# One decoder layer on eight cores: an activation table fetched earlier, two transposes and a modulation re-ordered, short V projections out of the finishing, the last attention head beside two convolution chunks

## The diff under test

Five edits. (1) A one-column Ln on ScalarE is emitted ahead of the last down projection of the own feed-forward. (2) The last mixer norm is modulated 18 us after its transposes are emitted instead of 8 (in the program's own reckoning of TensorE time), in three portions instead of one. (3) In the first pair the turn of own V is emitted right behind the last V projection, ahead of Q and K. (4) A V projection of 128 columns or fewer (the halo of group 0) doesn't advance the finishing of Q and K. (5) The attention of the last two pairs is no longer forced to its end ahead of, and within, the first convolution chunk: the last pair is forced to its end after the second one. For that the mask tables, the first chunk's accumulator and the load of one gate matrix change places.

```diff
--- before.py
+++ after.py
@@ -531,7 +531,7 @@
         def rest(self, acol, scol, post, dst, hurry):
             for c in range(KC):
                 m = modulated(dst[:, c, :], dst[:, c, :], c, acol, scol, "dve")
-                if c in (2, 5) and not hurry:
+                if c in (2, 5):
                     yield 1.0
             if post is not None:
                 yield 3.0
@@ -603,7 +603,7 @@
             tt(out=wd[:, j, :], in0=wd[:, j, :], in1=gtrows[:, gi, :], op=ALU.mult)
             yield 2.5
 
-    def ffn(passes, pre, post, head=None, flip=0, gates=None, each=None, late=None):
+    def ffn(passes, pre, post, head=None, flip=0, gates=None, each=None, late=None, last=None):
 
         seq = []
         for pi, (w, gi) in enumerate(passes):
@@ -677,6 +677,8 @@
                     L.finish(ups[units[i + 1].p])
                 pre(units[i + 1])
                 gu(units[i + 1], [0])
+            elif last is not None:
+                last()
             if u.tg == 0 and u.p in downs:
                 L.finish(downs[u.p])
             down(u, each if u.p == len(seq) - 1 else None)
@@ -749,7 +751,7 @@
             n2[0, tg] = Norm("n2", 1.5, tg, xn_a, 1, 16, 24, mid, put, hss[tg % 2], False, 15.0, before)
         else:
             P.op("pool", "dma_start", out=x1s_d[:, 4 * tg:4 * tg + 4, :], in_=xbuf[:, 4 * tg:4 * tg + 4, :], chan=("x1s", tg))
-            n2[1, tg] = Norm("n2", 0.0 if tg == 3 else 1.5, tg, xn_c[tg % 2], 3, 16, 24, None, None, None, tg == 3, 8.0 if tg == 3 else 11.0)
+            n2[1, tg] = Norm("n2", 0.0 if tg == 3 else 1.5, tg, xn_c[tg % 2], 3, 16, 24, None, None, None, tg == 3, 18.0 if tg == 3 else 11.0)
 
     h2h = C[:].rearrange("p (b k t) -> p b k t", b=4, k=KC)
 
@@ -788,7 +790,10 @@
         if u.pi == 1 and u.tg == 0:
             ring_load()
 
-    ffn([(f1, 0), (f1, 0)], pre, post_all, None, 0, gates)
+    def log_table():
+        act(out=xch[:, 2:3], in_=cols[:, 57:58], func=AF.Ln)
+
+    ffn([(f1, 0), (f1, 0)], pre, post_all, None, 0, gates, last=log_table)
 
     oc = [A[:, 8192 + tb * 6144:8192 + (tb + 1) * 6144] for tb in range(4)]
     oT = [o[:, 0:2048].rearrange("p (h t) -> p h t", h=4) for o in oc]
@@ -804,7 +809,8 @@
     sqb = [Dw[:, 11264 + i * 512:11264 + (i + 1) * 512] for i in range(2)]
     rrb = [Dw[:, 9216 + i * 1024:9216 + (i + 1) * 1024].bitcast(F32) for i in range(2)]
     tt(out=qk[:, 2:3], in0=qk[:, 0:1], in1=qk[:, 1:2], op=ALU.mult)
-    MT = {key: E[:, o:o + 512] for key, o in (((2, 2), 0), ((1, 1), 512), ((1, 0), 1024), ((0, 1), 6176), ((0, 0), 6688))}
+    MT = {key: E[:, o:o + 512] for key, o in (((2, 2), 0), ((1, 1), 6176), ((1, 0), 6688))}
+    MT.update({key: Dw[:, o:o + 512] for key, o in (((0, 1), 23552), ((0, 0), 24064))})
 
     def mask_tables():
 
@@ -867,8 +873,9 @@
                     else:
                         tt(out=dst, in0=shape(pss[pb][:, 0:ncols]), in1=shape(rr[:, 0:ncols]), op=ALU.mult)
                 return put
-        flush()
-        fins[0] = new
+        if kind != "v" or ncols > 128:
+            flush()
+            fins[0] = new
 
     def flush():
         puts = fins[1:]
@@ -981,8 +988,7 @@
                 ring_load()
                 ring_load()
             seq = [own(kind, tb) for tb in (0, 1, 2) for kind in "vqk"] + [halo(kind, x) for x in hg for kind in "vk"]
-            seq += [lambda: v_turn(0, NH[g], Vb), rest] + [own(kind, 3) for kind in "vqk"]
-            seq += [lambda: v_turn(16, 16, Vb)]
+            seq += [lambda: v_turn(0, NH[g], Vb), rest, own("v", 3), lambda: v_turn(16, 16, Vb), own("q", 3), own("k", 3)]
         else:
             seq = []
             for tb in range(4):
@@ -1010,10 +1016,10 @@
 
     wg_all = C[:].rearrange("p (o k n) -> p o k n", o=2, k=KC)
     wide_load(wg_all[:, 0], win_d[:, 7680:8704], "wga")
-    wide_load(wg_all[:, 1], win_d[:, 8704:9728], "wgc")
     xc = E[:, 0:4128].bitcast(F32).rearrange("p (n q) -> p n q", n=16)
     ctmp = [E[:, 4128 + i * 1024:4128 + (i + 1) * 1024].bitcast(F32) for i in range(2)]
-    caccs = [A[:, i * 4096:(i + 1) * 4096].bitcast(F32).rearrange("p (n q) -> p n q", n=16) for i in range(2)]
+    caccs = [ap.bitcast(F32).rearrange("p (n q) -> p n q", n=16)
+             for ap in [C[:, 8192:12288]] + [A[:, (fc % 2) * 4096:(fc % 2 + 1) * 4096] for fc in range(1, KC)]]
     cctr = [0]
 
     def conv_uc(fc, s):
@@ -1041,7 +1047,7 @@
 
     def conv_taps(fc, tb):
 
-        ca = caccs[fc % 2]
+        ca = caccs[fc]
         w0, w1, w2 = cw[:, fc, 0:1], cw[:, fc, 1:2], cw[:, fc, 2:3]
         a, b = ((0, 6), (6, 10), (10, 14), (14, 16))[tb]
         ts(out=ca[:, a:b, :], in0=xc[:, a:b, 1:129], scalar1=w2, scalar2=None, op0=ALU.mult)
@@ -1062,10 +1068,9 @@
             L.tick()
 
     n_att = len(order)
-    L.finish(atts[n_att - 2])
     for fc in range(KC):
         conv_uc(fc, (n_att + fc) % 3)
-        if fc == 0:
+        if fc == 1:
             L.finish(atts[n_att - 1])
             wab = Dw[:, 12288:16384].rearrange("p (h n) -> p h n", h=4)
             wcb = Dw[:, 16384:24576].rearrange("p (k n) -> p k n", k=KC)
@@ -1074,6 +1079,8 @@
         if fc >= 1:
             conv_b(fc - 1, (n_att + fc - 1) % 3)
             ring_load()
+            if fc == 1:
+                wide_load(wg_all[:, 1], win_d[:, 8704:9728], "wgc")
     for tb in range(4):
         conv_taps(KC - 1, tb)
     conv_b(KC - 1, (n_att + KC - 1) % 3)
```

## The computation

```python
# D=1024, D_FF=2816, 3 groups x 4 heads x 128; (window, dilation) = (128,1), (512,4), (2048,16)
h = modulate(rms_norm(x, norm_ffn1), sh1, sc1)
x = x + 0.5 * gt1 * swiglu(h, ffn1_w_gate, ffn1_w_up, ffn1_w_down)
h = modulate(rms_norm(x, norm_mix), sh2, sc2)
q, k, v, u, b_gate, c_gate, g_attn, g_conv = split(h @ w_in)
q = rms_norm(q, q_norm); k = rms_norm(k, k_norm)          # per head, over 128
for g, (window, dilation) in enumerate(DILATED_CONFIGS):   # keys at 0, d, .., window back
    o_g, lse_g = dilated_band_attention(q[g], k[g], v[g], window, dilation)
y_attn = merge_by_denominator(o_g, lse_g) @ w_attn_branch
y_conv = (b_gate * causal_conv3(c_gate * u)) @ w_conv_branch
x = x + gt2 * ((sigmoid(g_attn) * y_attn + sigmoid(g_conv) * y_conv) @ w_out)
x = x + 0.5 * gt3 * swiglu(modulate(rms_norm(x, norm_ffn2), sh3, sc3), ffn2_...)
```

## Where the time went without the edit

| | before |
|---|---|
| device time, median of 3 runs | 2414.03 us (2408.94 to 2418.44) |
| the profiled execution, its own time | 2409.29 us |
| its span on the slowest core | 2407.7 us (all cores: 2389.7 to 2407.7 us) |
| TensorE matmul busy | 2270.4 us, 94% of the span |
| VectorE, ScalarE, GpSimd busy | 46%, 25%, 21% |
| chain of waits that ended last | PE 84%, DMA 6%, ACT 2%, DVE 2% |
| mean granted TensorE clock of that core | 0.978 |

### Its profile

How to read it: one execution, slowest core, us unless ns; L and a number is a source line. 1 busy time by engine, 2 the same in 40 slices (tenths; PEclk the granted TensorE clock), 3 DMA queues, 4 the chain that set the end, 5 groups by cost and what they waited for, 6 DMA issues and landing times.

```text
span 2407.7 us, 32141 instructions; the slowest of 8 cores (2389.7 to 2407.7 us)
## 1 busy us (share of the span) xinstructions
PE 2270.4 (94%) x11524; PEld 1051.0 (44%) x11524; DVE 1098.9 (46%) x1876; ACT 609.0 (25%) x1044; POOL 513.8 (21%) x612
## 2 busy tenths in 40 slices
PE   3999999987999999989999999999999979999999
PEld 1444444433444444434444544444444434434444
DVE  1264544455534444454444444666434434454444
ACT  2501111132010111245676665211122211111110
POOL 2300201134201220133544535210011221020100
PEclk8999999999999999999999999999999989999999
DMA  9932713359536651474242535831111442150302
GB/s 184 169 47 36 100 23 53 53 145 205 85 48 87 88 93 48 101 145 59 33 47 37 56 40 78 117 37 26 49 48 49 105 80 27 14 83 10 53 36 105
DMA packets 260586, 174.48 MB, mean 72 GB/s; under 512 B 172112, under 2 KB 239824, under 8 KB 258512
## 3 DMA queue, kind: packets, MB, share of 16 engines
q0 software_dynamic: 152336, 135.82, 34.9%
q1 hardware_dynamic: 108096, 36.62, 8.0%
HBM read 221.56 MB, written 20.97 MB: 101 GB/s over the span
## 4 chain that ended last, share of the span: by engine, by line
PE 84%; DMA 6%; ACT 2%; issue 2%; DVE 2%; POOL 2%; SPq 1%; another core or an unknown queue 0%; DVEq 0%; ACTq 0%; POOLq 0%
PE ps L214 84%; DMA Dw<-ffn_w_gate 2%; DMA C<-C 1%; SPq L214 1%; ACT Dw L214 1%; ACT C L214 1%; DMA A<-xo 1%; POOL C L214 1%; DMA B<-C 1%; DVE A L214 1%; DMA B<-B 1%; DMA B<-Dw 0%; POOL rstd L214 0%; ACT A L214 0%; DMA A<-Dw 0%
## 5 line engine op out<-in xcount | busy, mean ns | idle before, releaser
L214 PE MATMUL ps<-B,Dw 128*128 128x512 bf16 x6144 | 1391.8, 384 | 40.5 <-DVE E L214 20.2
L214 PEld LDWEIGHTS ps<-B,Dw 128*128 128x128 bf16 x6144 | 600.7, 99 | 759.1 <-issue 83.4
L214 DVE TENSOR_TENSOR A<-ps,A 128x512 f32<-128x512 f32 (+2 forms) x768 | 480.5, 644 | 184.1 <-PE ps L214 177.4
L214 ACT ACTIVATE E<-ps 128x512 f32<-128x512 f32 x296 | 176.2, 596 | 1316.6 <-PE ps L214 1276.3
L214 PE MATMUL ps<-Dw,E 128*128 128x512 bf16 x2048 | 467.8, 380 | 29.1 <-DVE A L214 27.1
L214 DVE TENSOR_TENSOR E<-ps,E 128x512 bf16<-128x512 f32 (+1 forms) x288 | 199.0, 691 | 649.1 <-PE ps L214 642.0
L214 PEld LDWEIGHTS ps<-Dw,E 128*128 128x128 bf16 x2048 | 195.4, 98 | 285.0 <-issue 62.4
L214 ACT ACTIVATE Dw<-ps 128x512 bf16<-128x512 f32 (+2 forms) x280 | 163.3, 588 | 259.9 <-PE ps L214 256.7
L214 POOL DMA_DIRECT2D Dw<-ffn_w_gate x70 | 51.6, 737 | 451.6 <-PE ps L214 451.6
L214 POOL TENSOR_TENSOR Dw<-Dw,E 128x512 bf16<-128x512 bf16 x96 | 110.7, 1153 | 142.9 <-ACT Dw L214 142.7
L214 PE MATMUL ps<-B,C 128*128 128x512 bf16 x512 | 121.0, 379 | 0.0
(11 more groups left out here) (88 smaller groups left out, 1086.8 us busy)
## 6 DMA issues: line engine op xcount, KB each, us to landing
Dw<-ffn_w_down POOLq DMA_DIRECT2D x66, 256.0 KB, 10.5
Dw<-w_in POOLq DMA_DIRECT2D x60, 256.0 KB, 5.8
Dw<-ffn_w_gate POOLq DMA_DIRECT2D x56, 256.0 KB, 8.6
Dw<-ffn_w_up POOLq DMA_DIRECT2D x56, 256.0 KB, 10.5
C<-w_ada POOLq DMA_DIRECT2D x24, 512.0 KB, 8.1
A<-xo POOLq DMA_DIRECT2D x4, 2048.0 KB, 11.3
x1s<-A POOLq DMA_DIRECT2D x4, 2048.0 KB, 7.2
A<-x1s POOLq DMA_DIRECT2D x4, 2048.0 KB, 8.7
```

Of the source, the lines that this page charges most:

```text
L214: ins = getattr(engine, name)(*a, **kw)
```

## Timing with the edit

Run time went down by 0.58%.

The changed kernel took 2398.77 us (median of 5 runs, 2396.24 to 2400.44) against 2410.51 us for the kernel before (median of 5). The ratio is 0.9942, with a 95% interval of 0.9924 to 0.996: faster by 0.6%. The profiled execution's slowest core took 2397.2 us (core 4), and the eight cores 2380.5 to 2397.2 us, where they took 2389.7 to 2407.7 us before. Their mean went from 2399.8 to 2388.8 us. A few executions of these kernels are slower by over 5%, with one die at a mean granted clock of 0.85 to 0.93; all medians and ratios here are of the others.

A forecast was written before the change was run, and what follows sets the result against it. The prediction took TensorE to bound the kernel, with gains where it stands still and then runs at a lower clock. Its terms, 1.3 + 5.6 + 6 + 5 = 18 us, gave 2396 us, range 2383 to 2410 us.

The forecast's parts named there:

- the Ln table: First pair: loading the Ln table took 1.28 us; ahead of time it costs nothing, so 1.3 us are saved.
- the late modulation: Last norm, first pair: modulated after its transposes land, the 4.08 us TensorE wait and some 1.5 us slow matmuls go: 5.6 us.
- the group 0 ends: Where group 0 pairs end: half of TensorE's 2.43 us wait and part of the slow clock go, 2 us at each of three.
- the last pair: End of attention, spread over two chunks: most of 3.6 us waits and about 3 us slow clock go, less 1.5 us: 5 us.
- The earlier turn of own V: First pair: brings nothing, since it has its own queue and already started early; the next cast still waits, 4.37 us before.
- The strongest way to the other side: Second chunk: VectorE falls behind, stalling TensorE 10 us or more with a slower clock; late modulations delay last own block: 2420 us.

The follow-up runs named there:

- all seven kernels: The kernel before (2410.51 us), the changed kernel (2398.77 us) and five variants: one edit alone on the kernel before, and four with edits of the changed kernel taken back.
- five kernels: The changed kernel, the kernel before with only the short V edit (0.9965), and the changed kernel with early modulation (0.9963), forced ends (0.9958), or early Ln and V turn undone (0.9941).

## Review

### Why the prediction was right, and where it was not

The forecast was a gain of 18 us, from 2414.03 to 2396 us: 1.3 us for the Ln table, 5.6 us for the late modulation, 6 us for the group 0 ends and 5 us for the last pair. 2398.77 us was measured, inside the range. The time lies nearer to the forecast than the gain does, and that part is luck: the kernel before took 2410.51 us in the median of five executions, 3.5 us less than in the three from which the forecast started. The measured gain is 11.7 us (0.6%, with an interval of 0.4 to 0.8%). It comes from places between the first feed-forward and the end of the second convolution chunk where TensorE stands still and then runs slowly for a while, as the forecast said, and no matmul was removed. The edits are worth very different amounts.

**The main cause** of the gain, 6.8 of the 13.7 us by which the stages that the change touches fell, is that short V projections (128 columns) no longer push the finishing of Q and K one step on. Forecast were 6 us for the three group 0 ends; measured were 6.2 us with this edit alone and 5.9 us by taking it back. VectorE takes its instructions in order. Before, the product for K, which waits for ScalarE's Exp, stood ahead of the attention's sums, and TensorE waited 2.43 us for those sums, after 0.42 us for ScalarE's squares. Now the sums come first and it waits 1.61 us: 1.24 us less at each end, 3.7 us in all. The remaining 2.2 to 2.5 us are clock. With the long wait, 11 of the 24 stretches (three on each of eight cores) lasted 106.9 us or more and the others 105.3 to 105.7 us, in one and the same program. With the short wait all 24 lasted 104.2 to 104.6 us.

**The late modulation of the last norm.** Forecast were 5.6 us, from a wait of 4.08 us and 1.5 us of slow matmuls on the slowest core. Over eight cores the wait was 0.92 to 4.08 us, 2.4 us on average, since the transposes land at other moments on each. The first pair fell from 40.2 to 36.6 us, and with the modulation early again it took 40.1 us: 3.5 us. The whole 3.6 us are this edit's, since the pair took 36.6 us without the early Ln too. The mechanism was right; the term was taken from the core where it was largest.

**The Ln table.** The step "ahead of time it costs nothing, so 1.3 us are saved" failed. The load of 1.28 us stood on ScalarE in a place where TensorE did wait for it, but beside it ran another chain: ScalarE's sums of squares of the last norm, GpSimd's root (1.03 us), VectorE's scaling (2.29 us), then VectorE's product for Q, which frees the PSUM bank of the next projection. That chain ends at the same time with or without the table: the product for Q begins 9.17 to 9.18 us after the start of the pair on every core of all seven kernels. TensorE waited 1.73 + 0.52 us in this place before and 0.31 + 1.94 us after, 2.25 us both times, and without the early Ln the first pair still took 36.6 us. The Trainium skill, on the page "ScalarE: Activation LUTs", section "What ACT_TABLE_LOAD costs", puts a switch at about 1283 ns for the load and 2.66 us with the drain. The trace agrees on the load (1.28 us) but not on the sum: from the start of ScalarE's Square to that of the Ln behind it 1.90 us went by with the load between them and 0.48 us without, so the switch cost 1.42 us. No price was to be had here, because the load was not what ended last.

**The earlier turn of own V.** Forecast was nothing, since the transpose already started as soon as its V was cast. That is right as far as is known: the turn has a queue of its own, and moving it in the program changed the order of instructions on no engine. The wait of the next V cast stayed: TensorE waited 3.2 us on average for it before and 3.0 us after. No run undid this edit alone. With it and the early Ln both undone this wait was 4.0 us, on another chip, and why is open.

**The last pair beside two chunks.** Forecast were 5 us: 3.6 us of waits and 3 us of slow clock gone, less 1.5 us for a busier VectorE. The step that failed is that most of the waits would go. TensorE waited 7.9 us over both stretches before (mean of eight cores) and 7.4 us after: VectorE, at 19.29 of 23 us busy in the second chunk, gave nearly all of it back. The gain is the clock: on the cores shown it rose from 0.86 and 0.92 to 0.92 and 1.00, and 39.21 us of matmul time became 36.16 us. Both stretches fell from 46.8 to 43.5 us. 2.3 us of this go with the last two pairs no longer being forced to their ends: with that alone put back both stretches took 45.8 us. For the other 1.0 us no cause is shown. Sparing the finishing at short V projections alone gave 0.7 us here (46.1 us), but putting that step back in the changed kernel cost nothing (43.3 us).

**The sum.** The stages that the change touches fell by 3.6 us (first pair), 6.8 us (between the group 0 ends) and 3.3 us (end of the attention), 13.7 us in sum, where 18 us were forecast; the Ln table's 1.3 us, 2 us of the late modulation and 1.7 us of the end of the attention are missing, and the group 0 ends gave 0.8 us more. The mean of the cores' spans fell by 11.0 us, mainly because the stretch ahead of the first pair was 3.4 us longer in that execution. The early Ln, the only edit there, isn't the cause: from the last instruction on ScalarE ahead of it to the start of the pair 9.8 us went by on every core of all seven kernels, with it or without. The 3.4 us arose before it, where no edit acts, and over all kernels the mean of this stretch lies between 1052.0 and 1059.7 us, so they are scatter. The strongest way to the other side, VectorE falling behind in the second chunk by 10 us or more, has a true core: TensorE waits 4.9 us there. But these came in place of 4.5 us and without the slow clock.

### What to carry to other kernels

A wait that an edit removes is worth what the second chain beside it leaves; before a table load or any other single instruction is priced, follow the other inputs of the next instruction that waits. Where engines take work in order, look for a cheap call that pushes queued work one step ahead of something urgent: one condition in a helper gave more here than each of the larger moves. And a term read from the slowest core of one trace should be averaged over all cores when it depends on when a transfer lands.

### What the runs showed of the hardware

The same wait in the same program sometimes costs the clock and sometimes doesn't. TensorE's timeline in the kernel before, at the same group 0 end, on core 2 and then on core 4:

```profile
1153.89 0.38 PE L214 MATMUL ps<-Dw,A 128*128 128x128 bf16 x4 [2.44 <-DVE A L214]
...
1154.22 1.89 PE L214 MATMUL ps<-B,Dw 128*128 128x512 bf16 x8
```

```profile
1155.16 0.58 PE L214 MATMUL ps<-Dw,A 128*128 128x128 bf16 x4 [2.44 <-DVE A L214]
...
1155.75 3.62 PE L214 MATMUL ps<-B,Dw 128*128 128x512 bf16 x8
```

Eight matmuls of 512 columns took 1.89 us on one core and 3.62 us on the other, which is the step between 2.4 and 1.2 GHz: on core 4 the granted clock stood at half from 1154 to 1161 us. With waits of 0.42 and 2.43 us the stretch was long (106.6 us or more) in 11 of 24 cases before and in 12 of 24 in the changed kernel with short V projections advancing the finishing again. With 1.61 us it was so in none of 120 (five kernels, three stretches, eight cores). So the clock made the same program differ by up to 3.0 us between cores in one stretch, and waits shorter by 1.24 us in sum took that spread away. By the Trainium skill, page "TensorE: Matmul & The Clock Gate", section "What's actually happening", the clock gate stands at one of these two levels only, and the number of slow matmuls varies from run to run of one kernel. The trace agrees with both at these ends. They are not the only levels on record: where cores 6 and 7 of one execution fell behind the others by over 20 us early in the first feed-forward, the granted clock stood at 0.81 (core 6, 65 to 213 us).

At the end of the attention 7.4 us of waits spread between blocks of matmuls left the second stretch at clock 1.00, while 7.9 us of them closer together went with 0.85 to 0.92. In the four kernels that don't force the last two pairs to their ends the second chunk ran at 1.00 on all 32 cores, and in the three that do at 0.85 to 0.92 on all 24, with 3.6 to 5.0 us of waits against 4.8 to 4.9 us. How waits are placed can matter more than their sum. That the placing is the cause is argued: the order of the matmuls between them differs too.
